# Two gate tiles of the mixing projection loaded through the page ring and multiplied among the cached attention

## The edit

The last two tiles of the projection (the gate) leave it. They are loaded as two entries `("g", 0)` and `("g", 1)` of the list of page groups, each into a buffer of the ring. Each is worked in two halves of 128 columns: ScalarE rounds the half into `gg_high`, VectorE writes the rest to `ring_low`, which lies over the low parts' space, TensorE makes the same 24 matmuls of 320 columns, and the gate's SiLU is formed from an exponential (ScalarE), an addition, a reciprocal and a product (VectorE) in place of ScalarE's Sigmoid and a product. The halves stand at points 6, 7, 9 and 10. Two levels of the linear attention and the transposition of its values move to the points 0 and 1. As the gate needs `Hh` and `Hl` until then, the prompt's attention and the first pair's heads are kept in the tile `M` and copied to `Hh` and `Hl` at point 13. The buffer in `Hh`/`Hl` (`IN_H`) opens to pages only after the last half; a new buffer `IN_E` is added and `IN_C` lies elsewhere in part.

```diff
-A1, F1, O1, A2, MI, MO, A3, F2, O2, END = 0, 8, 52, 68, 74, 86, 90, 94, 116, 132
+A1, F1, O1, A2, MI, MO, A3, F2, O2, END = 0, 8, 52, 68, 74, 84, 88, 92, 114, 130
+NMI = MO - MI
...
-MI_TILES = [0, 1, 2, 3, 6, 7, 4, 5, 8, 9, 10, 11]
+MI_TILES = [0, 1, 2, 3, 6, 7, 4, 5, 8, 9]
+GG_TILE = 10
...
-for _lv in range(6):
-    GAPS[6 + _lv] += mix_fills(7 + _lv)
+for _lv in range(4):
+    GAPS[6 + _lv] += level_fills(_lv)
 GAPS[8] += [("nv", t) for t in range(3)]
-GAPS[10] += [("nvg", t) for t in range(3)]
...
+LEVEL_AT = {0: 4, 1: 5}
+GG_AT = {6: 0, 7: 1, 9: 2, 10: 3}
+RESTORE_AT = 13
...
-        PAGE_GROUPS += [("v", 0, 0, 0)] + [("k", 1, 2, bi) for bi in range(2)] + [("v", 0, 1, 0)]
+        PAGE_GROUPS += [("v", 0, 0, 0)] + [("k", 1, 2, bi) for bi in range(2)] + [("v", 0, 1, 0), ("g", 0, 0, 0)]
...
-        PAGE_GROUPS += [("v", _i, _j, 0)]
+        PAGE_GROUPS += [("v", _i, _j, 0)] + ([("g", 1, 0, 0)] if (_i, _j) == (1, 0) else [])
...
-BEGIN_AT = {GROUP_AT[("v", 1, 1, 0)]: IN_M, GROUP_AT[("v", 2, 2, 0)]: IN_W}
+BEGIN_AT = {GROUP_AT[("v", 1, 1, 0)]: IN_M, GROUP_AT[("v", 1, 0, 1)]: IN_H, GROUP_AT[("v", 2, 2, 0)]: IN_W}
 LAST_IN = {IN_H: GROUP_AT[("v", 2, 3, 0)], IN_M: GROUP_AT[("k", 3, 3, 1)], IN_W: GROUP_AT[("v", 3, 0, 0)],
-           IN_P: GROUPS + 2}
+           IN_P: GROUPS + 2, IN_E: GROUP_AT[("v", 1, 3, 0)]}
...
-    queue, last, buf, before = [(RING_AT[MI] + x) % R for x in range(R)] + [IN_C, IN_H, IN_P], {}, [], []
+    queue, last, buf, before = [(RING_AT[MO - R] + x) % R for x in range(R)] + [IN_C, IN_P, IN_E], {}, [], []
...
+            def gg_half(h):
+
+                bank = turn_bank(("gg", h))
+                low = gg_part(ring_low, h)
+                pe.wait_ge(gg_hi, h + 1)
+                for k in range(KT):
+                    pe.matmul(bank[:, 0:N], gg_high[:, k, :], Hh[:, k, :], start=(k == 0), stop=False)
+                    pe.matmul(bank[:, 0:N], gg_high[:, k, :], Hl[:, k, :], start=False, stop=False)
+                pe.wait_ge(gg_lo, h + 1)
+                for k in range(KT):
+                    m = pe.matmul(bank[:, 0:N], low[:, k, :], Hh[:, k, :], start=False, stop=(k == KT - 1))
+                m.then_inc(tp_filled, 1)
...
-            for n in range(1, 12):
+            for n in range(1, NMI):
                 pe.wait_ge(out_read, READ["MI"] + n - 1)
                 pair_slot(At(MI + n), "wide", 2 * (n % 2))
                 gap(n)
 
-            pe.wait_ge(out_read, READ["MI"] + 12)
+            pe.wait_ge(out_read, READ["MI"] + NMI)
             turn_keys(0, 0, 0)
             turn_keys(0, 0, 1)
             def point(x):
+                if x in LEVEL_AT:
+                    level(LEVEL_AT[x])
+                if x == 0:
+                    turn_back("nvg", CVG)
+                if x in GG_AT:
+                    gg_half(GG_AT[x])
                 if x in AT_POINT:
                     mix(AT_POINT[x])
...
+            def gg_round(h):
+
+                if h % 2 == 0:
+                    n = GROUP_AT[("g", h // 2, 0, 0)]
+                    act.wait_ge(page_landed[BUF[n]], 64 * TURN_IN[n])
+                if h:
+                    wait_fill(("gg", h - 1))
+                else:
+                    act.wait_ge(stored, 4 * 16)
+                act_(gg_high[:, :, :], gg_part(raw, h)).then_inc(gg_hi, 1)
+
+            def gg_exps(h):
+
+                wait_fill(("gg", h))
+                act_(M[:, CGG + h, :], tb(("gg", h))[:, 0:N], ACT.Exp, scale=-1.0).then_inc(gg_exp, 1)
...
+            def gg_rest(h):
+
+                dve.wait_ge(gg_hi, h + 1)
+                dve.tensor_tensor(gg_part(ring_low, h), gg_part(raw, h), f32(gg_high[:, :, :]), ALU.subtract
+                                  ).then_inc(gg_lo, 1)
+
+            def gg_gate(h):
+
+                v = M[:, CGG + h, :]
+                dve.wait_ge(gg_exp, h + 1)
+                step(dve.tensor_scalar(v, v, 1.0, None, ALU.add))
+                step(dve.reciprocal(v, v))
+                dve.tensor_tensor(v, v, tb(("gg", h))[:, 0:N], ALU.mult).then_inc(tp_dve, 1)
...
             def point(x):
+                if x == 0:
+                    level_masks(4)
+                    level_qk(5)
+                if x in GG_AT:
+                    gg_gate(GG_AT[x])
+                    if GG_AT[x] % 2 == 0:
+                        gg_rest(GG_AT[x] + 1)
+                if x == RESTORE_AT:
+                    kept_low()
                 if x in AT_POINT:
                     mix(AT_POINT[x])
```

More of the change, by code:

```diff
@@ L82 @@
 CLOSING = (1, 1, KT - 1)
-READ = {"F1": 1, "O1": 23, "MI": 31, "MO": 43, "F2": 47, "O2": 69}
+READ = {"F1": 1, "O1": 23, "MI": 31, "MO": 41, "F2": 45, "O2": 67}
 RING_ORDER = (list(range(A1, A1 + 5)) + [F1] + list(range(A1 + 5, A1 + 8))
@@ L162, in mix_fills @@
         fills += [("ps", 2 * k), ("ps", 2 * k + 1)]
[L163 to L166, removed]
     if k in (13, 14):
@@ L175, in mix_fills, with level_fills @@
     return fills
+def level_fills(lv):
+    return [("ga", lv, 0), ("ga", lv, 1)] + ([("ga2", 0), ("ga2", 1)] if lv == 0 else [])
 def key_fills(i, j):
@@ L183 @@
 PAGE_GROUPS = [("k", 0, j, bi) for j in range(4) for bi in range(2)]
-GAPS = [[] for _ in range(12)]
+GAPS = [[] for _ in range(NMI)]
 GAPS[0] = [("rg",)]
@@ L196 @@
 AT_POINT = {x: x - 4 for x in range(4, 11)} | {x: x + 1 for x in range(11, 19)}
+LEVEL_AT = {0: 4, 1: 5}
+GG_AT = {6: 0, 7: 1, 9: 2, 10: 3}
+RESTORE_AT = 13
 def point_fills(x):
-    return mix_fills(AT_POINT[x]) if x in AT_POINT and AT_POINT[x] != 12 else []
+    fills = level_fills(LEVEL_AT[x]) if x in LEVEL_AT else []
+    if x == 0:
+        fills += [("nvg", t) for t in range(3)]
+    if x in GG_AT:
+        fills += [("gg", GG_AT[x])]
+    return fills + (mix_fills(AT_POINT[x]) if x in AT_POINT else [])
 FILLS += key_fills(0, 0) + key_fills(0, 1) + point_fills(0) + key_fills(0, 2) + point_fills(1) + [("own", 0)]
@@ L244, in place_groups @@
         queue = [b for b in queue if n <= LAST_IN.get(b, n)]
-        b = queue.pop(0)
+        b = queue.pop(next(x for x, b in enumerate(queue) if b in IN_RING or PAGE_GROUPS[n][0] != "g"))
         queue.append(b)
@@ L272, in on_act @@
         return key[1] == 5
-    return key[0] in ("rg", "nk", "nv", "nvg", "pt", "kd", "sp")
+    return key[0] in ("rg", "nk", "nv", "nvg", "pt", "po", "kd", "sp") or key == ("pick", 0)
 def act_through(n):
@@ L376, in C @@
             return cst[0:rows, lo:hi]
+        with ExitStack() as lows:
+            ring_low = sb("ring_low", [P, R, SLOT], F32R, lows)
         with ExitStack() as weights:
@@ L399, in layer_kernel @@
         prmT = sb("prmT", [P, NPRM])
+        with ExitStack() as spent:
+            page_wr = sb("page_wr", [P, 512], F32, spent)
         wrg = sb("wrg", [P, KT, RANK])
@@ L404, in layer_kernel @@
         pages = sb("pages", [1, NB * NPAGE], I32)
+        with ExitStack() as spent:
+            page_zs = sb("page_zs", [P, 512], F32, spent)
         zsum = sb("zsum", [P, N])
@@ L407, in layer_kernel @@
         eb_kept = sb("eb_kept", [P, 2 * NS])
+        with ExitStack() as spent:
+            page_sg = sb("page_sg", [P, 2 * N], F32, spent)
+            page_hf = sb("page_hf", [P, 2 * N], F32, spent)
         sg = sb("sg", [P, 2, N])
@@ L435, in layer_kernel @@
             b_rows = sb("b_rows", [P, D], F32, rows)
+        with ExitStack() as late:
+            sb("below_late", [P, NCH * N + 4608], F32, late)
+            gg_high = sb("gg_high", [P, KT, P], F32R, late)
         with ExitStack() as mixer:
@@ L503, in page_at @@
             if b == IN_C:
-                half = (used_up, M[:, CVG:CVG + 4, :].rearrange("p c n -> p (c n)"))[j // 2]
-                return half[:, 512 * (j % 2):512 * (j % 2) + 512]
+                return (used_up[:, 0:512], used_up[:, 512:1024], page_zs[:, :], page_wr[:, :])[j]
+            if b == IN_E:
+                spent = M[:, CVG:CVG + 4, :].rearrange("p c n -> p (c n)")
+                return (spent[:, 0:512], spent[:, 512:1024], page_sg[:, 0:512], page_hf[:, 0:512])[j]
             if b == IN_P:
@@ L508, in page_at, with gg_part, kept_rows, kept_heads @@
             return ring[:, 4 * b + j, :]
+        def gg_part(t, h):
+            b = BUF[GROUP_AT[("g", h // 2, 0, 0)]]
+            at = slice(P * (h % 2), P * (h % 2) + P)
+            return t[:, b, :].rearrange("p (k f) -> p k f", k=KT)[:, :, at]
+        def kept_rows(x):
+            return M[:, :, :].rearrange("p c n -> p (c n)")[:, (3072, 2048)[x]:(3072, 2048)[x] + 2 * S]
+        def kept_heads():
+            return M[:, :, :].rearrange("p c n -> p (c n)")[:, 3584:3584 + HP * 2 * T].rearrange(
+                "p (c s) -> p c s", c=HP)
         def late_out(k):
@@ L560, in layer_kernel @@
         landed_a3 = [sem(f"landed_a3_{i}") for i in range(4)]
-        page_landed = [sem(f"page_landed_{i}") for i in range(GROUPS + 5)]
+        page_landed = [sem(f"page_landed_{i}") for i in range(GROUPS + 6)]
```

(123 more changed lines are left out.)

6 lines of the change are left out of this document (2 added, 4 removed).

## What the kernel has to compute

```python
qm, km, vm, qg, kg, vg, gg, rg = jnp.split(h @ w_mix_in, MIX_SPLITS, axis=-1)   # 1024 -> 3088
...
o_moba = moba_fn(qm, km, vm)             # sample rows: attention over 2048 cached rows in 128-row pages,
                                         # the best 3 of 8 blocks of 256 for each head and row
o_gla, s_fin = gla_chunked(qg, kg, vg, log_a, gla_s0, gla_chunk)
o = o * lax.rsqrt(jnp.mean(jnp.square(o), axis=-1, keepdims=True) + RMS_EPS) * norm_g
o_gla = o * jax.nn.silu(gg)              # the gate, 512 columns of the projection
mix = jnp.concatenate([o_moba, o_gla], axis=-1) @ w_mix_out
```

## The kernel as it stood

| | |
|---|---|
| time, median of 3 runs | 891.3 us (890.11 to 891.9) |
| span of the profiled execution | 888.6 us |
| TensorE matmul busy | 845.8 us (95%) |
| TensorE weight load busy | 750.0 us (84%) |
| VectorE busy | 544.4 us (61%) |
| ScalarE busy | 350.7 us (39%) |
| HBM read over the span | 196.04 MB, 225 GB/s |

### One profiled run, no edit

The page is one execution under the profiler, slowest core; times in us unless marked ns, Lnnn a source line. Parts: engine busy times, 40 slices in busy tenths (PEclk is TensorE's granted clock), DMA queues, the critical chain, the costliest instruction groups (busy, mean ns, idle before and its releaser), DMA issues. The chain is left out here.

```text
span 888.6 us, 17068 instructions
## 1 busy us (share of the span) xinstructions
PE 845.8 (95%) x6877; PEld 750.0 (84%) x6877; DVE 544.4 (61%) x850; ACT 350.7 (39%) x501; POOL 27.8 (3%) x32
## 2 busy tenths in 40 slices
PE   5999999999999999999998999889999999999994
PEld 2599888889999589998666777689699999999993
DVE  1565544545665689685786554545876766555556
ACT  2432322333344446354556444453543333334341
POOL 0000000000010000000000000002100000000002
PEclk9999999999999999999999999999999999999997
DMA  9986889887855653546999999999575556535421
GB/s 319 324 277 198 252 242 270 251 244 214 244 163 181 205 170 115 181 143 193 382 345 345 358 386 359 313 379 311 150 190 149 161 158 197 160 99 158 136 66 59
DMA packets 208004, 200.96 MB, mean 226 GB/s; under 512 B 9601, under 2 KB 161293, under 8 KB 207798
## 3 DMA queue, kind: packets, MB, share of 16 engines
q1 hardware_dynamic: 206532, 196.04, 70.4%
q0 software_dynamic: 704, 2.49, 0.8%
q10 hardware_dynamic: 690, 1.35, 0.5%
HBM read 196.04 MB, written 3.80 MB: 225 GB/s over the span
## 5 line engine op out<-in xcount | busy, mean ns | idle before, releaser
L836 PE MATMUL B<-Hh,wh 128*128 128x320 f32 x864 | 258.4, 313 | 0.0
L837 PE MATMUL B<-Hl,wh 128*128 128x320 f32 x864 | 255.0, 309 | 0.0
L1915 DVE TENSOR_TENSOR wl<-raw,wh 128x2048 fp32r<-128x2048 f32 x90 | 206.7, 2298 | 74.3 <-ACT wh L1522 74.1
L1522 ACT ACTIVATE wh<-raw 128x2048 fp32r<-128x2048 f32 x90 | 172.0, 1912 | 121.5 <-PE B L841 95.7
L836 PEld LDWEIGHTS B<-Hh,wh 128*128 128x128 f32 x864 | 162.2, 188 | 13.2 <-issue 12.6
L837 PEld LDWEIGHTS B<-Hl,wh 128*128 128x128 f32 x864 | 162.3, 188 | 0.3
L841 PE MATMUL B<-Hh,wl 128*128 128x320 f32 x864 | 144.3, 309 | 0.0
L841 PEld LDWEIGHTS B<-Hh,wl 128*128 128x128 f32 x864 | 131.2, 188 | 0.0
L836 PE MATMUL B<-Gh,wh 128*128 128x320 f32 x352 | 104.4, 311 | 0.0
L837 PE MATMUL B<-Gl,wh 128*128 128x320 f32 x352 | 103.7, 309 | 0.0
L1522 ACT ACTIVATE sg<-B 128x320 f32<-128x320 f32 x46 | 20.1, 437 | 203.0 <-PE B L841 193.2
(11 more groups left out here) (303 smaller groups left out, 921.3 us busy)
## 6 DMA issues: line engine op xcount, KB each, us to landing
raw<-in_w_ffn_in SPq DMA_DIRECT2D x88, 512.0 KB, 6.2
raw<-in_w_ada SPq DMA_DIRECT2D x60, 512.0 KB, 4.8
ring<-in_cache_k SPq DMA_DIRECT2D x88, 256.0 KB, 5.1
ring<-in_cache_v SPq DMA_DIRECT2D x76, 256.0 KB, 4.9
raw<-in_w_ffn_out SPq DMA_DIRECT2D x32, 384.0 KB, 3.4
raw<-in_w_mix_in SPq DMA_DIRECT2D x24, 512.0 KB, 4.8
raw<-in_w_ffn_out SPq DMA_DIRECT2D x32, 320.0 KB, 4.1
M<-in_cache_v SPq DMA_DIRECT2D x18, 256.0 KB, 4.8
```

Source lines behind the costliest of these rows:

```text
L836: pe.matmul(out, w, xh[k], start=start and k == 0, stop=False)
L837: pe.matmul(out, w, xl[k], start=False, stop=False)
L1522: return act.activation(out, in_, func, **kw)
L1915: dve.tensor_tensor(dst, raw_view(n), f32(wh[:, wbuf(n), :]), ALU.subtract).then_inc(lo_ready, 1)
```

## Measured

Change in run time: +3.2%.

The changed kernel took 920.4 us (917.08 to 921.89) against 891.6 us before in the same rounds: a ratio of 1.0325 (95% interval 1.0303 to 1.0347), 3.25% slower.

The account below looks back on a forecast made before the run. TensorE was taken to bound the projection, TensorE and DMA together the attention. Closing most of 9 us of page waits, plus 3 us of clock, against 2 to 4 us of costs, gave 883 us, 8 in 10 between 876.5 and 890.

Parts of the forecast that it names:

- Some 18 us of TensorE's work is moved and the attention starts that much earlier: Projection into attention: two tiles (14.5 us), two level groups and a transposition move; attention starts about 18 us earlier, carrying 18 more.
- Half of TensorE's 18 us of gaps were waits for pages, and most of these close: TensorE, 360 to 660 us: of 18 us of gaps, an estimated 9 us wait for pages; most of these close.
- The DMA stream gets some 12 us ahead: Attention's page loads: full rate up to 18 us earlier, less 5.4 us for 2.1 MB more, some 12 us ahead.
- Fewer gaps keep the clock up, worth 3 us: TensorE's granted clock, 0.83 and 0.91 in two stretches before: fewer gaps should keep it up, worth some 3 us.
- Against it stand 2 to 4 us of VectorE and buffers: Attention: VectorE's wait for exponentials and three-step gate before key copies, a shared half buffer and held page buffers cost 2 to 4 us.
- The other side, four stalls of 4 us by late banks, 897 us: First two pairs: four gate halves each stall TensorE 4 us through late-emptied banks, nothing closes, 897 us; slower by over 0.2%: 0.13.

## Review

### Why the prediction was wrong

The prediction said 883 us, faster; the kernel took 920.4 us against 891.6. The main cause is that the gate's work on ScalarE and VectorE, which ran beside dense projection matmuls before, now stands in those engines' order between the pieces that feed the attention. With no gate loads and no stand of the DMA queue at the gate's and the new buffer the kernel took 909.5 us; with that work left out too (but for one rounding and a copy of each bank), and all 96 gate matmuls kept, it took 891.9 us: 17.6 us. In the attention stretch alone, from the first key page turned to the weight tile behind the attention, the difference is 14.8 us; the other 3.0 us of the two profiled executions lie ahead of it, where both do the same. The second cause is the page queue: bringing the gate tile's buffer back into the order later, and nothing else, took the change from 920.4 to 909.8 us. Queue and gate loads taken away first, then the gate's work, the two are the whole loss: 10.5 and 14.8 us in the attention stretch, of the 25.8 by which that stretch grew beyond the moved work. They overlap: with the queue still standing, leaving out the forming of the gate alone gave 913.9 us, hardly clear of the change (5.2 us less in the attention stretch, against 8.0 with the queue free). That the place of the gate's work counts, and not only its amount, is read from the timeline; no run put the same work in another place.

Point by point:

- *Some 18 us of TensorE's work is moved and the attention starts that much earlier.* This held: the moved work is 18.5 us, and the attention's first transposition comes 18.6 us earlier, counted from the first long stretch of matmuls.
- *Half of TensorE's 18 us of gaps were waits for pages, and most of these close.* This is the step that failed first. The wait list of the kernel before had no wait in the attention that ended with a page; its largest items were 4.0 us in all for ScalarE's key copies and 2.8 and 2.0 us for VectorE. DMA queues at a share near 1 showed that the loads kept busy, not that TensorE waited for them. Gaps that other engines make are not filled by giving those engines more to do: in the changed kernel the gaps of the attention grew from 15.2 to 32.8 us.
- *The DMA stream gets some 12 us ahead.* It did not. One queue issues all page loads in order, and it stood 18.9 us at a buffer that opens only after the moved transposition, then 20.4 and 9.6 us at buffers that a gate tile held. Both were to be read in the diff: the gate tile keeps its buffer until its second half, while the four groups issued after it are consumed before that half, so their buffers came free behind a queue that could not take them.
- *Fewer gaps keep the clock up, worth 3 us.* With more gaps it went the other way: the mean granted clock of the attention stretch fell from 0.97 to 0.93 (0.987 to 0.972 over the whole execution), and TensorE's work there took 8.1 us more than before, beyond the moved work itself.
- *Against it stand 2 to 4 us of VectorE and buffers.* The mechanism was named, the size was wrong: 17.6 us for ScalarE and VectorE and 10.6 us for the buffer. What made it large is the formula and the place. Before, a half cost VectorE one product; after, an addition, a reciprocal and a product, 0.33, 2.15 and 0.49 us, behind the prompt's softmax and the choice of blocks, and a bank of TensorE hangs on the last of them (one gap of 5.3 us). With no gate loads, leaving out only the forming of the gate gave 11.7 us (8.0 in the attention stretch), rounding and splitting only once 10.2 us (6.0).
- *The other side, four stalls of 4 us by late banks, 897 us.* Four times 4 us on 891 would be 907 us, so its own sum does not give 897. The kind of stall was right, though the late bank was one long gap rather than four; the clock behind the gaps, the rounding ahead of key copies and the queue were not in it.
- Not foreseen at all: the linear attention's last levels, moved along with the tiles, lost the matmuls beside which their chain on VectorE and ScalarE had run. ScalarE copied the first keys only after it, and TensorE waited 4.4 us. Putting two exponentials behind the key copies took 891.9 to 886.0 us in the kernel without the gate's ScalarE and VectorE work.

That last run, 0.64% faster than before, fits the idea that the moved matmuls alone close some gaps: of those before, four of 0.6 to 1.4 us in the stretch from 475 to 526 us were gone or shorter, the gaps of the attention came to 14.0 us where they were 15.2, and its mean granted clock was 0.99 against 0.97. That gain is about as large as the loss by the linear attention's levels, so with the levels as changed the kernel without the gate's work only came back to the time before. It leaves out the gate's work and 2.1 MB of loads, so it does not say that a kernel with the gate gives any of it. That was not tried.

The Trainium skill, page "TensorE: Matmul & The Clock Gate", section "Architectural detail: the array is 16× 32×32, not 1× 128×128", says that ScalarE's and VectorE's queues are strictly first in, first out. The trace agrees: the exponential for the gate had ended at 488.2 us, and VectorE began the addition at 489.8, right behind the last step of the choice of blocks.

### What to carry to other kernels

Before moving matmuls into a stage with gaps, read in the wait list what ends those gaps; a busy DMA queue beside a waiting TensorE is no proof that it waits for data. A tile that moves takes its rounding, its epilogue and its buffer along: price them on the other engines in the new stage, and put its buffer back into an in-order queue behind the buffers that are released earlier. A chain that was free beside dense matmuls is not free where its engine also feeds TensorE.

### What the runs showed of the hardware

A reciprocal on VectorE over 128x320 float32 took 2.15 us where an addition of the same size took 0.33, 6.5 times as long. The Trainium skill, page "VectorE: DVE Perf Modes", section "First, the fixed hardware budget", describes the reciprocal as an iterative division with a repeat count of 8; the trace agrees in kind.

A gap of TensorE can cost more than its length. The stretch of the changed kernel in which TensorE came out of its 4.4 us gap:

```profile
400.00:405.00 5.00, 2.18 (x16) 1.70 (x16) 4.73 (x7) 0.07 (x1) 0.00 (x0) 0.97 0.52 182
405.00:410.00 5.00, 3.38 (x16) 2.63 (x20) 0.00 (x0) 5.00 (x10) 0.00 (x0) 0.50 0.00 0
410.00:415.00 5.00, 5.00 (x41) 3.06 (x34) 2.60 (x5) 0.67 (x2) 0.00 (x0) 0.85 0.02 3
```

The granted clock was 0.50, the lower level of 1.2 GHz, in 405 to 410 us, after TensorE had stood idle from 402.3 to 406.6, and back at 1.00 in 415 to 420. The scores behind that gap took 2.95 us; the next took 1.92.
